# Decoder trunk on 8 cores: weight-product units behind the score units in the load ring, made between the merge and the mixing output

### What is the reference?

```python
    m = g_a * y_a + g_b * y_b + g_c * y_c + g_d * y_d          # merge of four mixers
    x = x + m @ w_mix_out                                      # mixing output, 1024 x 1024
    q = (rmsnorm(x, g_xattn) @ w_q).reshape(n, t, X_HEADS, X_HEAD_DIM)
    s = jnp.einsum('nthd,nmhd->nhtm', q, mem_k.astype(q.dtype), preferred_element_type=jnp.float32)
    p = jax.nn.softmax(s * (X_HEAD_DIM ** -0.5), axis=-1)      # 4 heads, 256 memory tokens
    o = jnp.einsum('nhtm,nmhd->nthd', p.astype(x.dtype), mem_v.astype(x.dtype)).reshape(n, t, D_MODEL)
    x = x + o @ w_xo
    up, new_f = causal_dwconv(rmsnorm(x, g_ffn) @ w_up, buf_f, ffn_conv_w, ffn_conv_b)
    fa, fb = jnp.split(up, 2, axis=-1)
    x = x + (jax.nn.silu(fa) * fb) @ w_down
```

### What does the change do?

- The order of the units after the merge is xw, mx, ms, xv, q with p = 0 (it was mx, xw, ms, q, xv) and mx, ms, xv, xw with p = 1 (it was mx, ms, xw, xv).
- The products "xp" are made between the merge and the mixing output, not between the mixing output and the scores. For this the units "kv" (keys and values) are made one output chunk earlier: two in chunk 0, none in chunk 7. Of the 16 copies out of PSUM ScalarE does 12 and VectorE 4; it was 8 and 8.
- With p = 0 the norm of the second half of the columns now stands behind the first score tile, as with p = 1.
- The sample group's product with w_q or w_xo, which was one block behind the fifth score tile, is made in 8 chunks, each behind a chunk of the second half of the output. Its copy out of PSUM (p = 0) and its residual add (p = 1) move along.
- ScalarE copies the transposed tile t - 3 ahead of the exp of tile t, not behind it.

```diff
@@ -89,6 +89,9 @@
         if self.seen.get(sem.name, 0) < value:
             self.seen[sem.name] = value
             self.eng.wait_ge(sem, value)
+
+
+KVN = [(0, 1), (2,), (3,), (4,), (5,), (6,), (7,), ()]
 
 
 def instance_units(q):
@@ -125,12 +128,13 @@
         add("y", o)
         add("g", o, 1)
         if p == 0:
-            add("kv", o)
+            for n in KVN[o]:
+                add("kv", n)
             if 1 <= o <= 4:
                 add("qt", o - 1)
         elif o < 2:
             vs(14 + o)
-    for k in ("mx", "xw", "ms", "q", "xv") if p == 0 else ("mx", "ms", "xw", "xv"):
+    for k in ("xw", "mx", "ms", "xv", "q") if p == 0 else ("mx", "ms", "xv", "xw"):
         for i in range(4):
             add(k, i)
...
@@ -679,12 +684,27 @@
                     if sample is not None:
                         E.mark(P, kind + "S", o + 1)
 
-                def sample8(kind, src, name, release):
-                    fixed(6, (q, name), release)
-                    for o in range(8):
-                        ws = wt(kind, o // 2)
-                        ins = group(PS[:, 6, o * 64:(o + 1) * 64], lambda kc: tile(ws, (o % 2) * 8 + kc), src, 8)
-                    ins.then_inc(*E.up(P, name, 8))
+                def sample_chunk(kind, name, o, src, release):
+                    ws = wt(kind, o // 2)
+                    if o == 0:
+                        fixed(6, (q, name), release)
+                    ins = group(PS[:, 6, o * 64:(o + 1) * 64], lambda kc: tile(ws, (o % 2) * 8 + kc), src, 8)
+                    ins.then_inc(*E.up(P, name, o + 1))
+
+                if p == 0:
+
+                    w.wait_ge(*E.at(V, "kvc", 7))
+                    for i in range(4):
+                        xw = wt("xw", i)
+                        for j in range(4):
+                            ps = single((q, "xp", i, j), (V if i > 1 and j % 2 else A, "xp", i, j))
+                            for a in range(4):
+                                hm = (j % 2) * 4 + a
+                                for fc in range(2):
+                                    c = 2 * (hm // 2) + fc
+                                    ins = pe.matmul(ps[:, a * 128:(a + 1) * 128], VF[:, c, (hm % 2) * 128:(hm % 2 + 1) * 128], tile(xw, (j // 2) * 8 + c), start=(fc == 0), stop=(fc == 1))
+                            ins.then_inc(*E.up(P, "xp", i, j))
+                        free("xw", i)
 
 
                 proj8("mx", 0, MB, lambda kc: (V, "mb", kc))
@@ -697,24 +717,6 @@
                     if o == 2:
                         ones_half(P, A, A, q, 2, 0)
 
-                if p == 0:
-
-                    w.wait_ge(*E.at(V, "kvc", 7))
-                    for i in range(4):
-                        xw = wt("xw", i)
-                        for j in range(4):
-                            ps = single((q, "xp", i, j), (V if j % 2 else A, "xp", i, j))
-                            for a in range(4):
-                                hm = (j % 2) * 4 + a
-                                for fc in range(2):
-                                    c = 2 * (hm // 2) + fc
-                                    ins = pe.matmul(ps[:, a * 128:(a + 1) * 128], VF[:, c, (hm % 2) * 128:(hm % 2 + 1) * 128], tile(xw, (j // 2) * 8 + c), start=(fc == 0), stop=(fc == 1))
-                            ins.then_inc(*E.up(P, "xp", i, j))
-                        free("xw", i)
-                        if i == 1:
-                            ones_half(P, A, A, q, 2, 1)
-                            ones_sample(P, A, q, 2)
-
 
                 def scores(t):
                     ps = pair((q, "sc", t), (A, "ex", t))
@@ -732,23 +734,13 @@
                 scores(0)
-                if p == 1:
-                    ones_half(P, A, A, q, 2, 1)
+                ones_half(P, A, A, q, 2, 1)
+                if p == 0:
+                    ones_sample(P, A, q, 2)
                 for t in range(1, 8):
                     scores(t)
                     if t > 2:
                         turn(t - 3)
-                    if t == 4:
-                        if p == 0:
-                            w.wait_ge(*E.at(V, "hS", 2))
-                            sample8("q", hsm, "qS", (A, "qS"))
-                            for u in range(4):
-                                free("q", u)
-                        else:
-                            w.wait_ge(*E.at(A, "oS"))
-                            sample8("xw", lambda kc: QS[:, kc * 64:(kc + 1) * 64], "xS", (V, "xS"))
-                            for u in range(4):
-                                free("xw", u)
                 for u in range(4):
                     free("ms", u)
@@ -760,8 +752,16 @@
                 w.wait_ge(*E.at(A, "pt", 7))
                 for o in range(8):
                     proj1("xv", 1, o, PT, (V, "x", 1, o))
+
+                    if p == 0:
+                        w.wait_ge(*E.at(V, "hS", 2))
+                        sample_chunk("q", "qS", o, hsm, (A, "qS"))
+                    else:
+                        w.wait_ge(*E.at(A, "oS"))
+                        sample_chunk("xw", "xS", o, lambda kc: QS[:, kc * 64:(kc + 1) * 64], (V, "xS"))
                     if o % 2:
                         free("xv", o // 2)
+                        free("xw" if p else "q", o // 2)
                     if o == 2:
                         ones_half(P, A, A, q, 3, 0)
...
@@ -1099,6 +1100,14 @@
                             for i in range(4):
                                 w.wait_ge(*E.at(P, "mq", hd, i))
                                 act.activation(OUTU[hd % 2][:, i * 512:(i + 1) * 512], bank("mq", hd, i), AF.Identity, scale=1.0 / 16).then_inc(*E.up(A, "mq", hd, i))
+
+                if p == 0:
+
+                    for i in range(4):
+                        w.wait_ge(*(E.at(f"d_xv{i % 2}", q, i - 2) if i > 1 else E.at(f"d_ms{i % 2}", q, i + 2)))
+                        for j in range(0, 4, 1 if i < 2 else 2):
+                            w.wait_ge(*E.at(P, "xp", i, j))
+                            act.copy(OUTU[i % 2][:, j * 512:(j + 1) * 512], bank("xp", i, j)).then_inc(*E.up(A, "xp", i, j))
 
 
                 if p == 0:
@@ -1133,24 +1142,11 @@
                 if p == 1:
                     w.wait_ge(*E.at(P, "oS", 15))
                     act.copy(QS[:, :], PS[:, 6, :]).then_inc(*E.up(A, "oS"))
-                if p == 0:
-
-                    for i in range(4):
-                        w.wait_ge(*(E.at(f"d_xv{i % 2}", q, i - 2) if i > 1 else E.at(f"d_ms{i % 2}", q, i + 2)))
-                        for j in (0, 2):
-                            w.wait_ge(*E.at(P, "xp", i, j))
-                            act.copy(OUTU[i % 2][:, j * 512:(j + 1) * 512], bank("xp", i, j)).then_inc(*E.up(A, "xp", i, j))
-                        if i == 1:
-                            factor(P, A, 2, 1, None, True)
-                else:
-                    factor(P, A, 2, 1, None)
+                factor(P, A, 2, 1, None, p == 0)
                 for t in range(8):
-                    weights(t)
                     if t > 2:
                         turned(t - 3)
-                    if t == 4 and p == 0:
-                        w.wait_ge(*E.at(P, "qS", 8))
-                        act.activation(QS[:, :], PS[:, 6, :], AF.Identity, scale=1.0 / 16).then_inc(*E.up(A, "qS"))
+                    weights(t)
                 w.wait_ge(*E.at(P, "n", 2, 1))
                 for o in range(8):
                     square_x(0, o)
@@ -1164,6 +1160,9 @@
                     w.wait_ge(*E.at(V, "xS"))
                     square_sample(A, 3)
                 factor(P, A, 3, 1, None, p == 1)
+                if p == 0:
+                    w.wait_ge(*E.at(P, "qS", 8))
+                    act.activation(QS[:, :], PS[:, 6, :], AF.Identity, scale=1.0 / 16).then_inc(*E.up(A, "qS"))
 
 
...
-                        dve.tensor_copy(dst, src).then_inc(*E.up(V, "kvc", o))
+                        for n in KVN[o]:
+                            w.wait_ge(*E.at(A, "kv", n))
+                            if n == 0:
+                                w.wait_ge(*E.at("d_uso", q))
+                            src = SQf[:, (n % 2) * 512:(n % 2 + 1) * 512].rearrange("p (b m) -> p b m", b=2)
+                            dst = (KT if n < 4 else VF)[:, 2 * (n % 4):2 * (n % 4) + 2, :]
+                            dve.tensor_copy(dst, src).then_inc(*E.up(V, "kvc", n))
+
+                if p == 0:
+
+                    for i in (2, 3):
+                        w.wait_ge(*E.at(f"d_xv{i % 2}", q, i - 2))
+                        for j in (1, 3):
+                            w.wait_ge(*E.at(P, "xp", i, j))
+                            dve.tensor_copy(OUTU[i % 2][:, j * 512:(j + 1) * 512], bank("xp", i, j)).then_inc(*E.up(V, "xp", i, j))
 
                 def residual(kind, h, o):
                     unit = "xv" if kind == "x" else kind
@@ -1589,14 +1597,6 @@
                 if p == 0:
                     w.wait_ge(*E.at(P, "mxS", 8))
```

(59 more changed lines are left out.)

### What did one profiled run look like?

One profiled execution on the slowest core, in us unless ns is written; L12 is line 12 of the kernel. 1 busy time (PEld: TensorE's weight loads), 2 busy tenths in 40 slices (PEclk: granted clock), 3 DMA queues, 4 the chain that ended last, 5 costly groups with the idle time before them and its releaser, 6 DMA issues.

```text
span 2904.4 us, 44351 instructions; the slowest of 8 cores (2882.1 to 2904.4 us)
## 1 busy us (share of the span) xinstructions
PE 2724.0 (94%) x17052; PEld 1314.8 (45%) x17052; DVE 1575.8 (54%) x1729; ACT 1006.6 (35%) x1597; POOL 651.8 (22%) x793
## 2 busy tenths in 40 slices
PE   7889997999999998999998999889999899988996
PEld 3445553444444444444444455434444444444443
DVE  3854344674265445698257444547734644458952
ACT  3432234443233114454134221444423421244531
POOL 2221110243011000167113210004410110003651
PEclk9999998999999999999999999999999999999998
DMA  9657744487787532545764665447758784343441
GB/s 198 142 119 139 128 96 109 85 144 160 157 171 156 99 80 61 112 70 113 165 176 82 140 132 112 100 95 124 138 131 174 147 175 72 79 110 67 73 89 62
DMA packets 110429, 347.14 MB, mean 120 GB/s; under 512 B 13520, under 2 KB 22224, under 8 KB 109200
## 3 DMA queue, kind: packets, MB, share of 16 engines
q0 software_dynamic: 66672, 242.51, 47.7%
q1 hardware_dynamic: 43552, 101.80, 11.0%
HBM read 513.85 MB, written 38.88 MB: 190 GB/s over the span
## 4 chain that ended last, share of the span: by engine, by line
PE 80%; DVE 9%; DMA 4%; issue 3%; ACT 2%; POOL 2%; DVEq 0%; SPq 0%; POOLq 0%; ACTq 0%
PE PS L343 52%; PE PS L843 10%; PE PS L675 5%; DVE WU L1305 2%; PE PS L724 2%; PE PS L350 2%; PE PS L345 2%; PE PS L658 1%; PE PS L358 1%; DVE HB L1275 1%; DVE RX L1302 1%; DMA o_yp<-MR 1%; DMA xv<-WU 1%; PE PS L776 1%; DMA RING<-xv 1%
## 5 line engine op out<-in xcount | busy, mean ns | idle before, releaser
L343 PE MATMUL PS<-HB,RING 128*128 128x512 bf16 x6432 | 1479.5, 382 | 44.3 <-DVE MR L1305 14.7
L343 PEld LDWEIGHTS PS<-HB,RING 128*128 128x128 bf16 x6432 | 525.5, 98 | 624.5 <-issue 64.6
L1735 POOL DMA_DIRECT2D RING<-wall x364 | 200.5, 554 | 1567.9 <-PE PS L345 444.5
L1302 DVE SCALAR_TENSOR_TENSOR WU<-PS,PP,WU 128x1023 f32<-128x1023 f32 x352 | 450.3, 1280 | 104.4 <-ACT HF L1196 85.9
L1305 DVE TENSOR_TENSOR WU<-PS,WU 128x1024 f32<-128x1024 f32 (+1 forms) x144 | 176.2, 1224 | 450.1 <-PE PS L343 229.2
L1305 DVE TENSOR_TENSOR RX<-RX,PS 128x512 f32<-128x512 f32 (+1 forms) x160 | 122.8, 792 | 367.8 <-PE PS L843 126.4
L843 PE MATMUL PS<-MR,RING 128*128 128x512 bf16 x1408 | 314.4, 379 | 3.3 <-POOL MR L1838 3.3
L1081 ACT ACTIVATE WU<-PS 128x1024 f32<-128x1024 f32 x128 | 131.1, 1024 | 510.5 <-PE PS L343 256.7
L1191 ACT ACTIVATE WU<-PS,PP 128x1024 f32<-128x1024 f32 x176 | 211.2, 1201 | 221.5 <-PE PS L343 83.6
L345 PE MATMUL PS<-HS,RING 128*128 128x64 bf16 x1472 | 284.9, 194 | 0.0
L343 PE MATMUL PS<-MR,RING 128*128 128x512 bf16 x1024 | 246.8, 379 | 0.0
(11 more groups left out here) (245 smaller groups left out, 2407.8 us busy)
## 6 DMA issues: line engine op xcount, KB each, us to landing
RING<-wall POOLq DMA_DIRECT2D x364, 512.0 KB, 7.4
RX<-WU SPq DMA_DIRECT2D x128, 131.5 KB, 13.0
RING<-ckT POOLq DMA_DIRECT2D x32, 512.0 KB, 8.0
RING<-cvN POOLq DMA_DIRECT2D x32, 512.0 KB, 8.2
RX<-xpT SPq DMA_DIRECT2D x16, 512.0 KB, 17.4
RING<-ms POOLq DMA_DIRECT2D x16, 512.0 KB, 3.7
RING<-xv POOLq DMA_DIRECT2D x16, 512.0 KB, 6.9
xmid<-RX SPq DMA_DIRECT2D x16, 512.0 KB, 6.9
```

The costliest lines, as they stand in the source:

```text
L343: ins = pe.matmul(ps[:, h, :], lhs(kc), rhs(kc)[:, hs(h)], start=(kc == 0), stop=(kc == nk - 1))
L1302: return dve.scalar_tensor_tensor(out=out, in0=in0, scalar=scalar, in1=in1, op0=op0, op1=op1)
L1735: pool.dma_start(out=RING[s][:, :], in_=src).then_inc(*E.up(f"w{s}", name, by=16))
```

### How fast was the old version?

| | |
|---|---|
| time, 3 runs | median 2905.1 us (2901.05 to 3391.7) |
| profiled execution | 2905.94 us, span of the slowest core 2904.4 us |
| spans of the 8 cores | 2882.1 to 2904.4 us, granted clock 0.977 to 0.983 |
| TensorE busy | 2724.0 us, 94% of the span |
| VectorE, ScalarE, GpSimd busy | 54%, 35%, 22% |
| DMA | 347.14 MB moved, mean 120 GB/s |
| chain that ended last | TensorE 80%, VectorE 9%, DMA 4%, issue 3% |

### What was predicted before the run?

The prediction took TensorE, busy 94% of the span, to bound the kernel. Its terms, 31.5 + 8 - 6 = 33.5 us off 2905.1, gave 2872 us, between 2852 and 2892.

### What happened to the run time?

The edit saved 1.4% of the run time.

The changed kernel takes 2866.7 us in the median (lowest 2864.2), the kernel before took 2901.05 us at its lowest: ratio 0.986, 95% interval 0.982 to 0.990. The profiled executions had spans of 2904.4 and 2862.6 us, 41.8 us apart.

A forecast was written before the change was run, and what follows sets the result against it.

The forecast's parts named there:

- The wait for the output's product units ends: At the output's start: 24.1 us of TensorE waits for xv loads and 4 x 1.85 us of slow matmuls go, 31.5 us.
- The stage with the products gives back about 8 us of its 22: Making the products, p = 0 instances: fewer loads beside the stores return about 8 of 22 us, leaving 14.
- its way to the other side: Product stage waits longer for stores beside score and mixing loads; late up units stall every instance over 8 us; about 2915 us.
- 1.5 us an instance are given back at the output: At the output: q or xw and first up units load later, last tiles' softmax loses cover; 6 us lost over four instances.

### Why the forecast time held and two of its steps did not

By its lowest times the kernel got 36.9 us faster (2901.05 to 2864.2 us; ratio 0.986, median 2866.7 us), where 33.5 us were forecast and 2872 us with a range of 2852 to 2892. The main cause is the order in which the ring loads its last units before the ConvFFN. With the units that hold the output's products (xv) ahead of the sample's weights, and nothing else of the change but the sample's chunks, the kernel took 2858.7 us against 2901.6, 42.9 us less. The move of the products, which gives the change its name, costs 24.4 us: the same kernel without it took 2839.8 us where the changed one takes 2864.2.

1. *The wait for the output's product units ends; 24.1 us of waits and 4 x 1.85 us of slow matmuls, 31.5 us.* Right. The four waits are gone in every kernel with the new order and back, at 23.2 us, in the one with the old order and all else of the change. The slow matmuls were a little more than forecast, as the transposes and the next eight behind the first eight were slow too: 9.2 us in the four output stages, worked out as what is left of each stage over its length at full pace, its waits and the work that moved. The clock came back as forecast: the granted clock around the old wait was 0.89, and it is 1.00 there now.

2. *The stage with the products gives back about 8 us of its 22, as fewer loads run beside its stores.* This step failed: it gave back nothing. The stage takes 52.2 and 49.5 us from its start to the scores against 51.0 and 49.4, although two microseconds of the norm's matmuls have left it. The waits are 18.5 us, not 16.8. With the matmuls that are slow around them (in the stage, and before also in the scores) it is 24.6 us in the kernel before and 24.6 us in the changed one. The reason given was half the story. Stores are slow beside loads: they land in 10.4 us beside three weight loads and one score load, and in 3.8 us beside one score load. And with the products in their old place the new order takes those loads away: the sample's weights come later, and the product units, whose turn it is, wait for these very stores. There nearly all of the 24.6 us are gone, 19 us in this stage and 5.5 us in the scores behind it. But the products were moved to a place with other loads: two units of mixing weights and three of scores are issued within the first 7 us, and the stores land in 11.3 us. I looked at what leaves the queue (the sample's weights) and not at what else is released there. In the ring each freed unit lets a load go; right behind the merge, with the units of the merge and of w_xo falling free together, the DMA share is 1.00 for 9 us. The prediction did name this collision, as its way to the other side, with late up units beside it; the first came and the second did not. With four buffers, so that no copy waits for a store, the changed kernel took 2844.5 us, 19.7 us less, with the DMA engines as full as before. That is about the price of the wait, its slow clock included: TensorE was busy 2.31 of 9 us, the clock was granted at 0.50, that is at 1.2 GHz, and the mixing output's first 48 matmuls took 12.84 us, not 10.52 as in the kernel before. That the two levels are 1.2 and 2.4 GHz, and that the clock falls where TensorE is idle, is what the Trainium skill says on the page TensorE: Matmul & The Clock Gate, section What's actually happening; the trace agrees, with 0.50 in the stretch of the wait and 1.00 in the same stretch once TensorE was busy throughout.

3. *1.5 us an instance are given back at the output, 6 us, for late up units and for the cover that the old wait gave the softmax of the last tiles.* This failed too. The late up units arrive in time; no wait for their loads is in the trace. The cover was lost, and it costs 0.88 us an instance, a wait of the transposes for VectorE's last tiles. But in front of up the wait for VectorE fell from 1.8 to 0.8 us an instance; it did so in every kernel with the chunks of the sample's product in the output, and not in the one with the product in one block. From the output to up it is 34.6 us in each instance, before it was 35.0 to 35.6, with 1.9 us of the sample's product more in it and about 2.3 us of slow matmuls less. (With the order alone, and ScalarE's old order, it was 36.0 to 37.5 us, 4.8 us more in all: there the lost cover is a wait of 2.33 us an instance, which the next point explains.)

4. *What the forecast left out: ScalarE copies the transposed tile ahead of the next exp.* The diff had it, and the sum had no term for it. With the old order put back in the changed kernel it took 2887.7 us, 23.5 us more, and without the move the swap is worth 18.9 us (2858.7 to 2839.8; 17.2 us if each is taken against the kernel before of its own comparison). The waits that it removes are hard to see in the kernel before: 8.1 us in nine small waits. With the new load order and the old order on ScalarE they are 23.1 us in twelve with the products moved and 15.9 us in ten without. The wait for the output's units stood behind the last tiles and hid the lag; once it went, four waits of 2.33 us showed there. The loop is this: the transposes need the PSUM bank that the last copy releases, the copy stands behind an exp, and the exp behind the maximum of the newest scores. A wait of 2.06 us in it also brought 16 score matmuls to 5.30 us from 3.62. When I put the old order back I expected 4 to 8 us, and made the same mistake once more, by counting the waits of the kernel before.

So the total was close by luck: a gain that was forecast (8 us) did not come, a loss that was forecast (6 us) did not either, and a gain that was not in the sum stood in for a cost that was not in it. Taken one by one and in this order, load order -42.9, swap -18.9, move +24.4 us, the three add up to -37.4, with -36.9 measured; they were read as differences of lowest times, each good to about 2 us. The order counts: with the old load order, swap and move together brought 7.0 us or less. In the two traces the 41.5 us of the four instances are 24.1 us of waits for the product units, about 11 us of slow matmuls around them, 4 us less in front of up, 2.5 us less at the transposes, and nothing at the products. That the stores in the new place are slowed by the mixing and score loads rather than by something else there is what the issue lists show; no run held back those loads alone.

The Trainium skill says on the page DMA: Bandwidth & Descriptors, section Issuing engines are not separate DMA queues, that DMAs run on the same 16 engines and interleave whichever engine issues them. The traces agree: the stores are issued by SyncE and the loads by GpSimd, and the 512 KB stores took 3.8 us beside one load and 11.3 us beside five.

### What carries over to other kernels?

Where transfers share the DMA engines, the place of a store is judged by what its neighbourhood releases: list the buffers that fall free around the new place, since each starts a load beside the store. And see what the next units in order wait for: if they wait for the stores themselves, the stores have the engines to themselves. A wait that a change takes away can have hidden a smaller lag behind it, as here; look for in-order engines where an urgent copy stands behind work that depends on newer data, and put the copy first. And when one diff has three parts, price each: here the smallest (two lines exchanged) was worth 17 to 24 us with the new load order, and the largest cost 24.

### What was not expected of the hardware?

- The landing time of the 512 KB stores from SBUF to HBM (median of three) varied threefold with the loads beside them: 3.8 us with one, 10.4 us with four, 11.3 us with five.
- The clock follows single waits of some microseconds. In the nine microseconds after the products TensorE was 26% busy and the granted clock 0.50; with the wait for the store taken away it was 1.00 over the same stretch, and the mixing matmuls behind it were at full pace. The two stages got 12.6 and 9.9 us shorter, 22.5 us together. Of these 16.4 us are waits (18.5 us, of which 2.1 stay); the other 6.1 us are matmuls that ran slow around them.
